# Expert rows by two transfers a pick into two rings, in a hybrid decoder step on one core

### What does this kernel compute?

```python
def peer_block(h, w_peer_q, sub_keys, expert_u, expert_v):
    q = (h @ w_peer_q).reshape(t, PEER_HEADS, 2, PEER_HALF)
    s = jnp.einsum('thcd,chnd->thcn', q, sub_keys)
    s1, i1 = lax.top_k(s[:, :, 0], 16); s2, i2 = lax.top_k(s[:, :, 1], 16)
    ...                                    # 16x16 candidate sums, the best 16 -> eidx, scores best
    g = jax.nn.softmax(best, axis=-1)
    a = jax.nn.gelu(jnp.einsum('thkd,td->thk', expert_u[eidx], h), approximate=False)
    return jnp.einsum('thk,thkd->td', g * a, expert_v[eidx])
```

### Which lines change?

Each pick now has two gathers of 128 rows of 4 KB, from separate tensors `u` and `v`, each into its own ring: 9 slots for `u`, 11 for `v`, 80 KB of a partition in all where it was 72 KB. The `v` gather of a unit is issued two units after its `u` gather. A `u` slot is free when its product is done, a `v` slot when its sum is done. In the search part of each chunk no sum goes to VectorE any more (one in eight did). The SBUF room that is set aside for dynamic DMA is set to 8192 bytes by hand.

```diff
-RING, WRING, DIAGS = 9, 3, 4
+URING, VRING, BEHIND, WRING, DIAGS = 9, 11, 2, 3, 4
...
-        UV = sb("uv", [P, RING, 2 * D])
+        UV = sb("uv", [P, URING + VRING, D])
+        u_row = lambda u: UV[:, u % URING, :]
+        v_row = lambda u: UV[:, URING + u % VRING, :]
...
                     if u >= due(c, RANK, 0):
-                        return u % 8 == 7
+                        return False
...
-                if u >= RING:
-                    v = u - RING
+                if u >= URING:
+                    pool.wait_ge(dot, u - URING + 1)
+                pool.indirect_dma_start(
+                    u_row(u), None, d["u"], bass.IndirectOffsetOnAxis(ap=picked_rows(u), axis=0)
+                ).then_inc(u_landed[u % URING], 16)
+                if u >= BEHIND:
+                    issue_values(u - BEHIND)
...
+            def issue_values(u):
+                if u >= VRING:
+                    v = u - VRING
                     if by_dve(v):
                         pool.wait_ge(used_dve, dve_units[v])
                     else:
                         pool.wait_ge(used, pe_count[v])
-                which = IDX[:, c % 2, slot(t), i:i + 1] if t < NP - 1 else I8[:, i:i + 1]
                 pool.indirect_dma_start(
-                    UV[:, u % RING, :], None, d["uv"], bass.IndirectOffsetOnAxis(ap=which, axis=0)
-                ).then_inc(landed[u % RING], 16)
+                    v_row(u), None, d["v"], bass.IndirectOffsetOnAxis(ap=picked_rows(u), axis=0)
+                ).then_inc(v_landed[u % VRING], 16)
...
+                pe.wait_ge(v_landed[u % VRING], 16 * (u // VRING + 1))
                 pe.wait_ge(diag, pe_count[u])
...
+                dve.wait_ge(v_landed[u % VRING], 16 * (u // VRING + 1))
                 dve.wait_ge(weighed, u + 1)
...
-                dve.wait_ge(landed[u % RING], 16 * (u // RING + 1))
-                dve.tensor_tensor_reduce(UV[:, u % RING, 0:D], UV[:, u % RING, 0:D], HP[:],
+                dve.wait_ge(u_landed[u % URING], 16 * (u // URING + 1))
+                dve.tensor_tensor_reduce(u_row(u), u_row(u), HP[:],
                                          1.0, 0.0, ALU.mult, ALU.add, A[:, t % 2, i:i + 1]).then_inc(dot, 1)
...
-        "uv": np.concatenate([a["peer_u"][0], a["peer_v"][0]], 1),
+        "u": a["peer_u"][0],
+        "v": a["peer_v"][0],
...
-    nc = bacc.Bacc("TRN2", target_bir_lowering=False, num_devices=1)
+    nc = bacc.Bacc("TRN2", target_bir_lowering=False, num_devices=1, dynamic_dma_scratch_size=8192)
```

More of the change, by code:

```diff
@@ L606, in tail_stage @@
         AQ = rows_flat[0:HD, used_:used_ + 2 * NMAX].rearrange("p (s n) -> p s n", n=NMAX)
-        assert used_ + 2 * NMAX <= RING * 2 * D
+        assert used_ + 2 * NMAX <= (URING + VRING) * D
         probs = lambda c, x: later_probs[:, x % 2] if c else first_probs[:, x % 2]
@@ L619, in tail_stage @@
         Y = F[:, 6:8].rearrange("p a n -> p (a n)")
-        landed = [sem(f"landed{r}") for r in range(RING)]
+        u_landed = [sem(f"u_landed{r}") for r in range(URING)]
+        v_landed = [sem(f"v_landed{r}") for r in range(VRING)]
         (gain_in, ya_in, stored, tables, proj, act_took, dve_took, mset, squared, cleared, inverted, hset, found,
@@ L895, in issue, with picked_rows @@
                     pool.wait_ge(spread, 4)
-                if u >= RING:
-                    v = u - RING
+                if u >= URING:
[5 more added lines that the diff above has]
+                    issue_values(u - BEHIND)
+            def picked_rows(u):
+                t, i = divmod(u, PICK)
+                return IDX[:, chunk_of(t) % 2, slot(t), i:i + 1] if t < NP - 1 else I8[:, i:i + 1]
+            def issue_values(u):
+                if u >= VRING:
+                    v = u - VRING
                     if by_dve(v):
@@ L936, in _ @@
             units(UNITS)
+            for u in range(UNITS - BEHIND, UNITS):
+                issue_values(u)
         @block.tensor
@@ L972, in weigh_in @@
                     mm = pe.matmul(Y[0:m, half * 512:(half + 1) * 512], DG[:, (pe_count[u] - 1) % DIAGS, 0:m],
-                                   UV[:, u % RING, D + half * 512:D + (half + 1) * 512],
+                                   v_row(u)[:, half * 512:(half + 1) * 512],
                                    start=False, stop=(pe_count[u] == pe_count[unit(t, picks(t) - 1)]),
@@ L1542, in accumulate @@
                 t, i = divmod(u, PICK)
-                v, w = UV[:, u % RING, D:2 * D], WP[:, t % 2, i:i + 1]
+                v, w = v_row(u), WP[:, t % 2, i:i + 1]
+                dve.wait_ge(v_landed[u % VRING], 16 * (u // VRING + 1))
                 dve.wait_ge(weighed, u + 1)
```

### What did one profiled run look like?

The page is one execution under the profiler, slowest core; times in us unless marked ns, Lnnn a source line. Parts: engine busy times, 40 slices in busy tenths (PEclk is TensorE's granted clock), DMA queues, the critical chain, the costliest instruction groups (busy, mean ns, idle before and its releaser), DMA issues.

```text
span 3588.3 us, 33492 instructions
## 1 busy us (share of the span) xinstructions
PE 3027.4 (84%) x9652; PEld 1685.7 (47%) x9652; DVE 2551.2 (71%) x5686; ACT 1346.6 (38%) x3945; POOL 1088.7 (30%) x1252
## 2 busy tenths in 40 slices
PE   7988988687999998577878898899688988878877
PEld 4536875244555554233444444445245545455421
DVE  3233148987677789977677768789987777756864
ACT  2222114388322333465662222343344444413343
POOL 0000013333233234333343333333343333333342
PEclk9988999789999999788889999999798989867999
DMA  3213449999999999899999999999999999989998
GB/s 123 69 39 119 118 141 422 391 393 401 382 417 422 387 346 370 341 402 411 394 407 422 422 414 422 409 422 402 406 398 414 395 413 406 394 346 422 422 421 364
DMA packets 235102, 1274.62 MB, mean 355 GB/s; under 512 B 45198, under 2 KB 65486, under 8 KB 99366
## 3 DMA queue, kind: packets, MB, share of 16 engines
q0 software_dynamic: 152064, 1107.36, 75.6%
q1 hardware_dynamic: 81126, 160.72, 12.6%
q10 hardware_dynamic: 1728, 4.39, 0.3%
HBM read 1258.98 MB, written 13.40 MB: 355 GB/s over the span
## 4 chain that ended last, share of the span: by engine, by line
PE 32%; DVE 23%; DMA 22%; issue 7%; ACT 5%; POOL 1%; SPq 0%; DVEq 0%; POOLq 0%; ACTq 0%
DMA tl_uv<-in_uv,tl_idx 22%; PE tl_f L972 11%; DVE tl_uv L1570 9%; PE tl_f L1234 7%; DVE tl_acc L1551 4%; PE tl_f L1262 3%; PE tl_f L1178 3%; PE tl_f L1245 2%; PE tl_f L1033 1%; PE tl_f L1146 1%; PE tl_f L1097 1%; POOL tl_uv L903 1%; DVE tl_eq L1670 1%; PE tl_f L1169 1%; ACT L1309 1%
## 5 line engine op out<-in xcount | busy, mean ns | idle before, releaser
L903 POOL DMA_INDIRECT tl_uv<-in_uv,tl_idx x1056 | 1041.5, 986 | 1886.4 <-PE tl_f L972 1132.4
L1570 DVE CUSTOM_DVE_ANT_0 tl_uv<-tl_uv,tl_f 128x1024 f32<-128x1024 f32 x1056 | 1267.8, 1216 | 414.2 <-DMA tl_uv<-in_uv,tl_idx 396.8
L972 PE MATMUL tl_f<-tl_uv,tl_diag 128*128 128x512 f32 (+1 forms) x2460 | 1292.0, 667 | 299.8 <-ACT tl_diag L1281 292.8
L972 PEld LDWEIGHTS tl_f<-tl_uv,tl_diag 128*128 128x128 f32 (+1 forms) x2460 | 480.9, 207 | 957.3 <-issue 480.9
L1309 ACT ACTIVATE tl_ge<-tl_a 128x1 f32<-128x1 f32 x1056 | 210.5, 199 | 1253.2 <-DVE tl_a L1570 1201.6
L1551 DVE SCALAR_TENSOR_TENSOR tl_acc<-tl_uv,tl_w,tl_acc 128x1024 f32<-128x1024 f32 x433 | 554.8, 1281 | 71.3 <-ACT tl_w L1293 71.2
L1293 ACT ACTIVATE tl_w<-tl_ge,tl_weight 128x1 f32<-128x1 f32 x1024 | 301.5, 294 | 33.2
L1262 PE MATMUL tl_f<-H,w_tail 128*128 128x384 f32 (+2 forms) x1024 | 262.5, 411 | 7.0 <-DVE H L1895 6.8
L1281 ACT ACTIVATE tl_diag<-K,tl_w 128x128 f32<-128x128 f32 (+1 forms) x615 | 244.4, 397 | 45.2 <-PE tl_f L972 25.8
L1234 PE MATMUL tl_f<-H,w_tail 128*128 128x256 f32 (+2 forms) x768 | 235.7, 463 | 2.1 <-DVE tl_ya L1841 2.1
L1262 PEld LDWEIGHTS tl_f<-H,w_tail 128*128 128x128 f32 x1024 | 178.9, 193 | 102.8 <-issue 36.6
(11 more groups left out here) (244 smaller groups left out, 2884.8 us busy)
## 6 DMA issues: line engine op xcount, KB each, us to landing
w_tail<-in_w_merge SPq DMA_DIRECT2D x80, 512.0 KB
w_tail<-in_w_peer SPq DMA_DIRECT2D x64, 576.0 KB
w_tail<-in_w_conv SPq DMA_DIRECT2D x36, 512.0 KB
tl_uv<-in_uv,tl_idx POOLq DMA_INDIRECT x1056
w_tail<-in_w_mix SPq DMA_DIRECT2D x32, 512.0 KB
X<-in_cache SPq DMA_DIRECT2D x48, 128.0 KB
X<-in_x SPq DMA_DIRECT2D x8, 536.0 KB, 6.8
o_y<-tl_acc ACTq DMA_DIRECT2D x8, 512.0 KB
```

What stands on the lines that cost most here:

```text
L903: pool.indirect_dma_start(UV[:, u % RING, :], None, d["uv"], bass.IndirectOffsetOnAxis(ap=which, axis=0)).then_inc(landed[u % RING], 16)
L972: mm = pe.matmul(Y[0:m, half * 512:(half + 1) * 512], DG[:, (pe_count[u] - 1) % DIAGS, 0:m], UV[:, u % RING, D + half * 512:D + (half + 1) ...
L1570: dve.tensor_tensor_reduce(UV[:, u % RING, 0:D], UV[:, u % RING, 0:D], HP[:], 1.0, 0.0, ALU.mult, ALU.add, A[:, t % 2, i:i + 1]).then_inc( ...
```

### What were the times without the change?

| | |
|---|---|
| median of 3 runs | 3589.3 us |
| profiled execution, own time / span | 3590.14 us / 3588.3 us |
| PE / DVE / ACT / POOL busy | 3027.4 / 2551.2 / 1346.6 / 1088.7 us |
| software DMA queue (the gathers) | 152064 packets, 1107.36 MB, 75.6% of 16 engines' span |
| hardware DMA queue of SyncE (weights, keys, pages) | 81126 packets, 160.72 MB, 12.6% |
| first product (L1570) starts | 537.7 us |
| POOL idle between two gathers with nothing to wait for | 0.30 us |
| share of the chain that ended last | PE 32%, DVE 23%, DMA 22%, issue 7%, ACT 5%, POOL 1% |

### What did the forecast say?

The prediction took DMA to bound the kernel from 540 us on. Its terms summed as 3589 - 48 + 25 = 3566 us, with 3568 us likeliest and 8 times in 10 between 3490 and 3655 us.

### Did it help?

Change in run time: +0.91%.

| | before | after |
|---|---|---|
| median | 3590.5 us | 3622.4 us |
| lowest, highest of 4 runs | 3583.8, 3594.0 us | 3620.2, 3630.7 us |
| profiled execution, own span | 3588.3 us | 3619.8 us |
| PE / DVE / POOL busy | 3027.4 / 2551.2 / 1088.7 us | 3059.3 / 2531.7 / 2232.2 us |

The kernel after takes 1.0091 times as long as before, 95% interval 1.0071 to 1.0111: 32 us slower. The prediction had 22 us faster.

The account below looks back on a forecast made before the run.

Parts of the forecast that it names:

- A third of the room of 145 us: DMA from 540 us on: all bytes at 420 GB/s would save 145 us; a third was estimated to return, -48 us.
- The sums that leave the search about cancel: Search part: each moved sum saves VectorE 1.28 us and costs PE 2 x 0.667 us, a few dozen times; about no effect.
- Rows of 4 KB cost little: Gathered rows of 4 KB instead of 8 KB: little cost, since such rows loaded at 422 GB/s early on.
- POOL is at 91% of its time: POOL's issuing: 2112 gathers plus other work take 2763 of 3048 us, so queue refills hardly outpace draining; cost 25 us.
- +25 us on the two transfers together: The forecast's only added cost: 2112 gathers instead of 1056, 25 us for POOL's slow refilling, with 4 KB rows costing little.
- strongest way to the other side: POOL's issue becomes the pace: losing a further 5% waiting, kernel near 3650 us; no own chance, slower by over 0.2% 0.38.

### Why was the prediction wrong?

The main cause of the outcome is that each pick takes two gathers instead of one. That alone, with slots and releases as before, made the kernel 85 us slower (3677.9 against 3592.4 us). The two rings, with `v` rows fetched two picks later, gave 55 us back (3623.0 us with every sum on the engine that had it before; the smaller room for dynamic DMA alone changed nothing, ratio 1.0002), and what is left is the measured 32 us.

Point by point:

- *A third of the room of 145 us up to the rate of 420 GB/s comes back by earlier released slots and more bytes outstanding, -48 us.* The size is near, the way to it is not shown, so the nearness is in part luck. Once the transfers are split, the rings are worth 55 us, but the mean rate did not rise towards 420 GB/s: it is 400 GB/s before, 390 with the split alone and 396 after. POOL's waits for slots did fall from 1749 to 213 us, but the split alone already brought them down to 294 us, while it cost time. What the rings visibly changed is VectorE's wait for rows, 519 us with the split alone, where a product waited for both halves, and 368 us with its own ring for `u`. Slots released earlier, more bytes outstanding and products that start at `u` were not tried one by one.
- *The sums that leave the search about cancel, 1.28 us of VectorE against 2 x 0.667 us of PE each.* The conclusion is right: with them back on VectorE the kernel takes 3623.0 us, with them on PE 3622.4 us. The reading is not: the trace has four matmuls for a sum where the program has two, and PE's 1292 us for the 623 sums that VectorE does not do are 2.1 us each. The 27 sums moved PE's busy time by 36 us without moving the end.
- *Rows of 4 KB cost little, since such rows loaded at 422 GB/s early on.* This step failed. From 2000 to 2300 us, where the DMA is full, it moved 412 GB/s both after and with the split alone, and 420 GB/s both before and with POOL loaded by additions; so the lower rate goes with the 4 KB gathers and not with POOL's load. (The kernel before with the smaller room alone had 417 GB/s there, because of short dips; cut into 40 slices, most of its stretch lies at 420 to 426 GB/s, and most of the one after at 410 to 415.) The loads of the first 26 us still run at 422 GB/s, but they are plain loads from SyncE's queue, not all in rows of 4 KB, and no price for gathered rows. By the rate, 1219 MB at 412 instead of 420 GB/s, the estimate is 57 us.
- *POOL is at 91% of its time, and I put 25 us on that.* The utilisation was right (90% measured), the price was too small, and this is the second half of the failure. Loading POOL with small additions in the kernel before, with no byte more and to 85% of its time, cost 32 us, a part of which may be VectorE's sums, which that work slowed by 22 us in all. In the changed kernel one small addition a pick, 402 us more work on POOL, made it 113 us slower, and there VectorE's sums grew by 4 us only. With an eighth of the gathered bytes left out in both kernels, there was a stretch of 240 us in which the changed one's POOL issued without a break, its gaps never longer than 0.3 us, and the DMA moved 338 GB/s; the kernel before moved 376 GB/s there, with 130 us of waiting for slots. An engine at 90% has little to catch up with: after a wait of some us POOL issues a gather of 0.52 MB every 1.25 us, a pick in 2.5 us, where the DMA took 2.9 us for one. Before, POOL could issue a pick, 1.05 MB, in 1.25 us.

The sum put +25 us on the two transfers together; they measured +85 us. That term, in both of its parts, is what turned 22 us faster into 32 us slower. The prediction's strongest way to the other side, that POOL's issuing becomes the pace, came true in part: POOL's share of the chain that ended last rose from 1% to 16% (25% with the split alone), but it still waits 213 us for slots, and the lower rate of the gathers had no place in that way.

How the 85 us divide between rate and POOL is not settled. The estimate of 57 us for the rate and the 32 us of the loaded POOL add up to 89 us, but that they come near 85 us proves nothing, since the second figure has VectorE's share in it and was taken at a lower load. The run that was to have two gathers with large rows hit another limit, and a kernel with 4 KB rows and one gather was not tried. Nor was `u` and `v` in separate tensors told apart from the size of a row. With an eighth of the bytes left out in both kernels the changed one was behind by 83 us instead of 32 us; how much of that growth is POOL's and how much is a smaller gain by the rings was not measured.

### What carries over to other kernels?

Splitting a transfer to release its halves sooner buys buffer time and pays in issuing: first multiply the number of transfers by their time on the issuing engine plus the gap behind it (here 0.95 + 0.30 us), and compare it with the time in which the DMA moves the same bytes. At 90% of the stretch, as here, the issuing engine can cost time though it is not full. That its waits for slots have gone says little: they fell from 1749 to 294 us by a split that made the kernel 85 us slower. A fair test is to load the engine a little more and see whether the end moves. Take the rate of a row size from transfers of the same kind (gathered rows, the same queue, a full DMA), not from plain loads at another place of the trace.

### What did the runs show of the hardware?

- An indirect gather costs POOL 947 ns for 128 rows of 8 KB, 948 ns for 128 rows of 4 KB and 906 ns for 64 rows of 8 KB (medians): nearly all of it goes by the transfer. Single gathers take nearly 2 us, and the mean is 986 ns before and 1036 ns after.
- With gathers into 64 partitions at a time the DMA moved 228 GB/s from 2000 to 2300 us, about half of the 420 GB/s before, with their queue at 98% of the engines, though lower and upper halves followed each other in the queue. The Trainium skill, SBUF — State Buffer, section "Door 1: The DMA port swizzle", says that bandwidth depends on how many of the 16 ports the partitions reach, and that adding 64 to the partition switches to the other port of the pair; partitions 0 to 63 reach half of the ports and 64 to 127 the other half, and the 228 GB/s agree with that. That both gathers of a pick fetched the same rows was not told apart from it.
- Small POOL additions beside VectorE's sums lengthened those from 1281 to 1333 ns in the mean, while the products (1214 ns against 1216) were left alone; the additions themselves took 284 ns in the median, 349 ns in the mean and up to 1610 ns.
- Setting the room for dynamic DMA to 8192 bytes by hand, instead of the default, left the time as it was (ratio 1.0002) with up to nine gathers of 128 rows outstanding.
- The DMA share does not tell the rate: 1.03 came with 412 GB/s (4 KB rows) and 1.01 with 420 GB/s (8 KB rows), and in the changed kernel small additions on POOL, with nothing else changed, made the gathers' queue keep each engine for 2877 us instead of 2809 us, with the same packets and bytes.
